# A new order for sign counts, filling products, the mixed chunk and the bias store in a two-layer decoder kernel

**Profile.** The page is one execution under the profiler, slowest core; times in us unless marked ns, Lnnn a source line. Parts: engine busy times, 40 slices in busy tenths (PEclk is TensorE's granted clock), DMA queues, the critical chain, the costliest instruction groups (busy, mean ns, idle before and its releaser), DMA issues.

```text
span 1041.3 us, 15136 instructions
## 1 busy us (share of the span) xinstructions
PE 982.8 (94%) x5706; PEld 799.6 (77%) x5706; DVE 630.5 (61%) x1080; ACT 525.8 (50%) x907; POOL 331.2 (32%) x428
## 2 busy tenths in 40 slices
PE   4998999999999899989999888999999999999997
PEld 3887789988877677767676666888888888888885
DVE  5312889959969781445444562665539394889252
ACT  6423677886755334544545463433437272766221
POOL 1310216546645422433131454110412222215200
PEclk8998999999999999999999998999999999999999
DMA  8243102201223323331010444221321111103152
GB/s 258 61 60 63 42 1 62 61 2 29 65 70 101 92 71 101 104 132 51 12 52 31 142 148 146 101 101 60 101 61 42 50 52 41 47 26 104 47 202 81
DMA packets 73919, 80.06 MB, mean 77 GB/s; under 512 B 5192, under 2 KB 58488, under 8 KB 73848
## 3 DMA queue, kind: packets, MB, share of 16 engines
q1 hardware_dynamic: 72576, 77.49, 23.7%
q10 hardware_dynamic: 1272, 1.62, 1.3%
HBM read 60.23 MB, written 18.35 MB: 75 GB/s over the span
## 4 chain that ended last, share of the span: by engine, by line
PE 67%; DVE 3%; ACT 3%; issue 2%; DMA 2%; POOL 1%; ACTq 0%; POOLq 0%; DVEq 0%
PE ps L1732 19%; PE ps L1734 19%; PE ps L1733 19%; PE ps L1981 3%; PE ps L1965 2%; PE ps L1917 1%; ACT pT L1103 1%; PE ps L1824 1%; DMA g_two<-gla_d 1%; ACT qkH L1086 1%; DVE qkL L1486 1%; PE ps L1912 1%; DMA gla_d<-g_two 1%; PE ps L2044 1%; PE ps L1825 1%
## 5 line engine op out<-in xcount | busy, mean ns | idle before, releaser
L1732 PE MATMUL ps<-hH,wH 128*128 128x512 f32 x384 | 157.3, 410 | 4.5 <-DVE qkL L1486 4.5
L1733 PE MATMUL ps<-hL,wH 128*128 128x512 f32 x384 | 151.2, 394 | 0.0
L1734 PE MATMUL ps<-hH,wL 128*128 128x512 f32 x384 | 151.1, 394 | 0.0
L1732 PE MATMUL ps<-h1H,w_slot_H 128*128 128x512 f32 x256 | 99.9, 390 | 0.0
L1734 PE MATMUL ps<-h1H,w_slot_L 128*128 128x512 f32 x256 | 99.8, 390 | 0.0
L1733 PE MATMUL ps<-h1L,w_slot_H 128*128 128x512 f32 x256 | 99.7, 390 | 0.0
L650 POOL TENSOR_TENSOR wL<-raw,wH 128x1024 fp32r<-128x1024 f32 x32 | 79.3, 2483 | 63.9 <-ACT wH L846 63.4
L1350 DVE TENSOR_SCALAR_CACHE_REDUCE junk<-score,cand 128x768 bf16<-128x768 f32 (+3 forms) x128 | 96.6, 809 | 1.1
L1732 PEld LDWEIGHTS ps<-hH,wH 128*128 128x128 f32 x384 | 73.0, 190 | 23.7 <-issue 9.9
L1734 PEld LDWEIGHTS ps<-hH,wL 128*128 128x128 f32 x384 | 72.9, 190 | 15.8
L1733 PEld LDWEIGHTS ps<-hL,wH 128*128 128x128 f32 x384 | 73.2, 191 | 13.2
(11 more groups left out here) (269 smaller groups left out, 2306.1 us busy)
## 6 DMA issues: line engine op xcount, KB each, us to landing
raw<-in_even_w_in SPq DMA_DIRECT2D x32, 512.0 KB, 4.2
xt<-in_x SPq DMA_DIRECT2D x16, 512.0 KB, 6.5
raw<-in_odd_w_in SPq DMA_DIRECT2D x16, 512.0 KB, 3.9
gate_d<-gst SPq DMA_DIRECT2D x16, 256.0 KB, 2.3
raw_row<-in_even_w_out SPq DMA_DIRECT2D x8, 512.0 KB, 3.3
x_d<-xt SPq DMA_DIRECT2D x8, 512.0 KB, 2.6
raw_row<-in_odd_w_out SPq DMA_DIRECT2D x8, 512.0 KB, 3.2
xt<-x_d SPq DMA_DIRECT2D x8, 512.0 KB, 4.8
```

The source lines that it names most:

```text
L1732: pe.matmul(dst, lH, rH, start=k == 0, stop=False)
L1733: pe.matmul(dst, lH, rL, start=False, stop=False)
L1734: return pe.matmul(dst, lL, rH, start=False, stop=k == nk - 1)
```

**Timings so far.**

| | us |
|---|---|
| time, median of 3 runs (lowest, highest) | 1041.27 (1038.85, 1043.87) |
| the profiled execution: its time, its span | 1043.11, 1041.3 |
| TensorE busy in the span | 982.8 |
| VectorE, ScalarE, GpSimd busy | 630.5, 525.8, 331.2 |
| TensorE busy in 80 to 100 us, granted clock | 16.82 of 20, 0.74 |
| TensorE busy in 580 to 600, 620 to 640 us | 16.04, 13.77 of 20 |
| TensorE's wait for the first low part of the mixed result (msL) | 3.5 |

**Task.**

```python
proj = h @ even_w_in[e]
(aq, ak, av, ag, iq, ik, iw, bq, bk, bv, bg, blr) = jnp.split(proj, even_pts, axis=-1)
# sparse attention, by blocks of 128 queries, 8 heads of 64
il = jnp.einsum('bthd,bsd->bths', qib, k_idx) * IDX_DIM ** -0.5
score = jnp.einsum('bth,bths->bts', wb, jax.nn.relu(il))
score = jnp.where(causal[None], score, -jnp.inf)
_, idx = lax.top_k(score, topk)                     # 256 keys of each query
bias = rel_table[t5_bucket(q_pos[None, :, None] - idx)]
logits = jnp.einsum('bthd,btkhd->bthk', qb, k_sel) * dh ** -0.5 + bias
p = jax.nn.softmax(logits, axis=-1)
a_out = jnp.einsum('bthk,btkhd->bthd', p, v_sel) * jax.nn.silu(ag)
# gated linear attention, chunks of 64
g_out = head_rmsnorm(gla_chunked(bq, bk, bv, log_a)) * jax.nn.silu(bg)
mix = jnp.concatenate([a_out, g_out], axis=-1) @ even_w_out[e]
x = x + rmsnorm(mix, post_norm[layer])
```

**Patch.** The mixed chunk's second half moves from the last to the third place of five, the copies of the index keys to partitions 64 to 127 are started then, and the bias store follows them instead of preceding the scores. The rectified scores get four buffers instead of two. The 64 sign sums get a new order: one beside each of 24 value tiles, all for block 6, twelve beside the keys, and two beside each of the first fourteen gate halves for block 7, the first of these directly behind the gate's sigmoid, ahead of the key copy `kn`. The parts of the next pair's projection are spread over all eight steps of a pair. The halves of the output weight are split one to two steps later, and TensorE waits for them one by one. Two masks and GLA steps change places on VectorE.

```diff
@@ -129,7 +129,7 @@
     rawm = at("rawm", [P, KD, P], F32, R1 + 40 * KB)
     mxH = at("mxH", [P, KD, P], F32R, R1 + 44 * KB)
     mxL = at("mxL", [P, KD, P], F32R, R1 + 48 * KB)
-    relu = at("relu", [P, 2, T], F32, R1 + 52 * KB)
+    relu = at("relu", [P, 4, T], F32, R1 + 44 * KB)
     iwblr = at("iwblr", [P, T], F32, R1 + 40 * KB)
     reltab = at("reltab", [BUCKETS, A_HEADS], F32, R3 + 32 * KB)
     nbt = at("nbt", [BUCKETS, 3 * P], F32, R3 + 33 * KB)
@@ -277,7 +277,7 @@
         return c % 4 if c < C_BQK else c % 2
 
     N_IQ = C_AV + 1
-    FIRST = [(c, hf) for hf in range(2) for c in range(N_IQ)]
+    FIRST = [(c, 0) for c in range(N_IQ)] + [(c, 1) for c in (0, 1, C_AV, 2, 3)]
 
     PRODUCTS = [("first", q) for q in range(2 * N_IQ)] + [("iw",)]
     PRODUCTS += [(name, i, t) for name, i in (("av", 0), ("av", 1), ("bv", 0)) for t in range(NT)]
@@ -323,11 +323,11 @@
         return turned, turned + 1, min(turned + 3, 15)
 
     SUMMED_BESIDE, DECAYED_BESIDE = (30, 37), (37, 42)
-    MASK_BESIDE = (46, 49, 55)
+    MASK_BESIDE = (46, 49, 55, 59)
     STATE_BESIDE = (49, 51, 57)
-    SIGNS_VALUE = [2, 1] * (3 * NT // 2)
-    SIGNS_KEYS = [2, 1, 2, 1, 2, 1, 2, 1]
-    SIGNS_GATES = [2] * 6 + [1] * 4 + [0] * 6
+    SIGNS_KEYS = [2, 1] * 4
+    SIGNS_GATES = [2] * 14 + [0] * 2
+    SIGN_ORDER = [1] * (3 * NT) + [1, 0, 1] * 4 + [0] * 28
 
     INDEXED = []
     for n in range(len(QBS) * PAIRS):
@@ -442,11 +442,13 @@
 
     parts = [(p, f, part) for p in range(PAIRS) for f in range(4) for part in range(4)][8:]
     FILLERS, ended = [], {}
-    for a, count in enumerate([4, 4, 2, 2, 2, 2, 0, 0] * 3 + [4, 4]):
+    for a, count in enumerate([4, 4, 2, 2, 1, 1, 1, 1] + [1, 3, 4, 2, 2, 2, 1, 1] * 2 + [1, 3, 4]):
         FILLERS.append(parts[:count])
         for p, f, part in parts[:count]:
             ended[p, f] = a
         parts = parts[count:]
+
+    WOE_STEP = (27, 28, 29, 30, 31, 32, 32, 33)
 
     def filler(a):
 
@@ -495,12 +497,12 @@
         sp.dma_start(rawm[:, :, 0:BQ - IK], w_even[:, :, IK:BQ]).then_inc(mixed_in, 16)
         sp.dma_start(rawm[:, :, IW_BLR_AT:IW_BLR_AT + RANK], w_even[:, :, BLR:BLR + RANK]).then_inc(mixed_in, 16)
         sp.dma_start(w2[IW_BLR_AT:IW_BLR_AT + RANK, :, :], even_gate_w2[0].rearrange("r (a c) -> r a c", a=2)).then_inc(w2_in, 16)
-        for c in range(3, 8):
+        for c in range(3, 7):
             load_raw(c)
-        sp.wait_ge(proj_free, low_count("first", 2 * N_IQ - 1))
+        sp.wait_ge(proj_free, low_count("first", FIRST.index((C_AV, 1))))
         sp.dma_start(ikH[64:P, :].bitcast(F32), ikH[0:64, :].bitcast(F32)).then_inc(ik_twice, 16)
         sp.dma_start(ikL[64:P, :].bitcast(F32), ikL[0:64, :].bitcast(F32)).then_inc(ik_twice, 16)
-        for c in range(8, C_AG + 3):
+        for c in range(7, C_AG + 3):
             load_raw(c)
 
         def store_gla(t):
@@ -659,7 +661,9 @@
 
         def settle_signs():
 
-            j, b = divmod(next(settles), len(SIGNED))
+            s = next(settles)
+            b = SIGN_ORDER[s]
+            j = SIGN_ORDER[:s].count(b)
             w, col = (SIGNED[b] + 1) * P, slice(BY_COUNT + b, BY_COUNT + b + 1)
             up_f, up_i, tried_b = bit_up_f[:, b, :], bit_up_i[:, b, :], tried[:, b:b + 1]
             pool.wait_ge(signs_summed[b], j + 1)
@@ -718,8 +722,7 @@
             for c in (8 + 2 * i, 9 + 2 * i):
                 low(c)
             for t in range(NT):
-                for n in range(SIGNS_VALUE[i * NT + t]):
-                    settle_signs()
+                settle_signs()
 
         pool.wait_ge(proj_full, nth_product("bqk", BQK_ORDER[0], 0))
         pool.memset(tri_f[:, :], 0.0).then_inc(pool_step, 1)
@@ -745,9 +748,11 @@
             for hf in range(2):
                 pool.wait_ge(proj_copied, copy_count("g", C_AG + i, hf))
                 pool.tensor_tensor(gst[:, hf, :], gst[:, hf, :], g_sig[:, :], ALU.mult).then_inc(silu_done, 1)
+                if SIGNS_GATES[2 * i + hf] > 1:
+                    settle_signs()
                 if hf:
                     low(C_AG + 2 + i)
-                for m in range(SIGNS_GATES[2 * i + hf]):
+                if SIGNS_GATES[2 * i + hf]:
                     settle_signs()
 
         def scale_gla(t):
@@ -791,8 +796,9 @@
                 for j in range(2):
                     if a == ended[p - 1, 2 + j] + 1:
                         low(C_PAIR + 2 * p + j)
-            if 26 <= a < 34:
-                low(C_WOE + a - 26)
+            for k in range(KD):
+                if a == WOE_STEP[k]:
+                    low(C_WOE + k)
         for t in range(1, NT):
             if t == 2:
                 low(C_ODD)
@@ -921,8 +927,6 @@
             if q == 3:
                 act.wait_ge(bias_sum, 1)
                 act.activation(brow[:, :], ps[0:A_HEADS, 7, 0:3 * P], ACT.Copy).then_inc(bias_row, 1)
-                act.wait_ge(bias_row, 1)
-                act.dma_start(bias_d, brow[:, :].unsqueeze(1).to_broadcast([A_HEADS, P, 3 * P])).then_inc(bias_out, 16)
             if q == 6:
                 high(4)
             if q == 7:
@@ -933,10 +937,10 @@
             for e in range(2):
                 n = QBS.index(qb) * A_HEADS + 2 * c + e
                 act.wait_ge(sc_full, n + 1)
-                if n >= 2:
-                    act.wait_ge(acc_done, n - 1)
+                if n >= 4:
+                    act.wait_ge(acc_done, n - 3)
                 b = IX_BANK[n % 3]
-                act.activation(relu[:, n % 2, 0:banks * w].rearrange("p (b w) -> p b w", b=banks),
+                act.activation(relu[:, n % 4, 0:banks * w].rearrange("p (b w) -> p b w", b=banks),
                                ps[:, b:b + banks, 0:w], ACT.Relu).then_inc(relu_done, 1)
 
         def values_out(name, s, t):
@@ -950,12 +954,13 @@
         def sum_signs():
 
             s = next(sums)
-            j, b = divmod(s, len(SIGNED))
+            b = SIGN_ORDER[s]
+            j = SIGN_ORDER[:s].count(b)
             qb, col = SIGNED[b], slice(BY_COUNT + b, BY_COUNT + b + 1)
             if s == 0:
                 act.wait_ge(cand_zero, 1)
             else:
-                act.wait_ge(signs_summed[(s - 1) % len(SIGNED)], (s - 1) // len(SIGNED) + 1)
+                act.wait_ge(signs_summed[SIGN_ORDER[s - 1]], SIGN_ORDER[:s].count(SIGN_ORDER[s - 1]))
             if j == 0:
                 act.wait_ge(diag_done, QBS.index(qb) + 1)
             else:
@@ -963,11 +968,15 @@
             act.activation(signs[:, 0:(qb + 1) * P], score_of(qb), ACT.Sign, bias=cand[:, col].bitcast(F32), scale=-1.0,
                            accum_out=cnt[:, col]).then_inc(signs_summed[b], 1)
 
-        act.wait_ge(bias_out, 16)
+        act.wait_ge(bias_row, 1)
+        act.wait_ge(ik_twice, 32)
+        act.dma_start(bias_d, brow[:, :].unsqueeze(1).to_broadcast([A_HEADS, P, 3 * P])).then_inc(bias_out, 16)
         for i, (name, a, b) in enumerate(INDEXED):
             if name == "score":
                 relus(a, b)
             else:
+                if b == NT - 2:
+                    act.wait_ge(bias_out, 16)
                 values_out(name, a, b)
             if i in (7, 11):
                 high(C_AV + 2 + (i == 11))
@@ -975,14 +984,12 @@
             high(c)
         for t in range(NT):
             values_out("av", 1, t)
-            for n in range(SIGNS_VALUE[t]):
-                sum_signs()
+            sum_signs()
         for c in (10, 11):
             high(c)
         for t in range(NT):
             values_out("bv", 0, t)
-            for n in range(SIGNS_VALUE[NT + t]):
-                sum_signs()
+            sum_signs()
         for c in (12, 13):
             high(c)
         for pr, g_l in ((0, g_a), (1, kdec[:, 1, :])):
@@ -1005,8 +1012,7 @@
                 act.activation(g_n0[:, :], g_n0[:, :], ACT.Ln, bias=onet).then_inc(ln_ready, 1)
             if t == 5:
                 act.activation(g_n1[:, :], g_n1[:, :], ACT.Ln, bias=onet).then_inc(ln_ready, 1)
-            for n in range(SIGNS_VALUE[2 * NT + t]):
-                sum_signs()
+            sum_signs()
 
         def exponents(pr):
             if pr:
@@ -1059,6 +1065,8 @@
             else:
                 act.wait_ge(decs_ready, 2)
             act.activation(g_sig[:, :], ps[:, q % 2, :], ACT.Sigmoid).then_inc(proj_copied, 1)
+            if SIGNS_GATES[i] > 1:
+                sum_signs()
             if hf:
                 high(c + 2)
             for t in range(NT):
@@ -1067,7 +1075,7 @@
             for t in range(NT):
                 if i == gla_at(t)[2]:
                     gla_result(t)
-            for m in range(SIGNS_GATES[i]):
+            if SIGNS_GATES[i]:
                 sum_signs()
         act.wait_ge(o_out, NT)
         act.activation(grms, gssq, ACT.Sqrt, bias=epst, scale=1.0 / B_VAL).then_inc(gla_root, 1)
@@ -1108,8 +1116,9 @@
             for p, f in ended:
                 if ended[p, f] == a - 1:
                     split_pair(p, f)
-            if 26 <= a < 34:
```

(26 more changed lines are left out.)

**Estimate beforehand.** TensorE is busy 983 of 1041 us, so only its 58 us idle and low-clock stretches can give time. Terms -3 -3 -2 +3.5 -4 make about -8.5 us: 1033 us, range 1026 to 1041.

**Effect.** Run time went up by 0.7%.

| | before | after |
|---|---|---|
| median of ten runs, us (lowest, highest) | 1041.44 (1038.48, 1043.87) | 1049.0 (1046.12, 1051.51) |
| ratio, 95% interval | | 1.007 [1.0054, 1.0086] |
| the profiled execution, us | 1043.11 | 1046.12 |
| TensorE busy, us | 982.8 | 983.9 |

The change costs 7.6 us. The profiled execution of after is the fastest of its ten and that of before lies above its median, so the two traces are only 3.0 us apart (spans 1044.3 and 1041.3): they show where time moved, and the medians how much.

The account below looks back on a forecast made before the run.

Parts of the forecast that it names:

- Start of the scores: Score entry: about 3 us less waiting, 3 from the clock, 2 from score buffers and one sign per value tile.
- the clock would no longer fall: Score entry: the slow stretch of about 10 us goes, returning 4 to 5 us at about 60%, counted as 3.
- Gate stage: Gate halves: a 1.1 us sign count before kn lengthens three TensorE waits by about 1.1 each, losing 3 to 4 us.
- Attention: Attention steps: spreading the clustered filling products returns 6 of 15 us of TensorE waits, less 2, so 4 gained.
- the late second product of each pair: Attention: the next pair's second product ends just one step before its first logits, costing 2 us.
- The last wait for the mixed result: End of attention: TensorE's final wait of 3.5 us for the mixed result stays.
- The late last mask: Gate stage: the last mask comes later, behind the thirteenth half, with little slack before the first pair results.
- The way to the other side: Clock falls anyway, sign counts and late mask cost 8 us, late products stall first logits: about 1047 us; slower 0.09.

**Why the prediction was wrong.**

The forecast was 1033 us, faster than before; measured were 1049.0 us, slower by 0.7%. The main cause: in the last eight steps of attention SyncE issued the gate loads for the GLA output behind rows of the output weight, and the change splits these rows one step later. With those gate loads alone issued earlier, the changed kernel took 1041.47 us: set against the kernel before on the same chip it is 0.3 us faster instead of 7.6 slower, so this alone is worth 7.9 us. The second cause is the order of signs and masks around the gate halves, 7.4 us: with the filling products and the steps of the output weight put back, the changed kernel still took 1040.1 us, where the kernel before with the start of the scores alone changed took 1032.63. Together they outweigh that start's true gain of 9.1 us.

- **Start of the scores, forecast at 8 us with the value tiles: right.** This part alone, still without the new signs at the value tiles, took 1032.63 us against 1041.76 before. The wait of 2.6 us went. That the clock would no longer fall, to which the forecast gave 60%, came true: it was 1.00 from 80 to 100 us in the profile of the changed kernel (0.81 and 0.68 before); with this part alone it came true in part, 0.83 in the first half and 1.00 in the second.
- **Gate stage, forecast at a loss of 3 to 4 us: right in mechanism, too small.** TensorE's waits for the key copy `kn` grew from 3.3 to 6.9 us, as the forecast of 1.1 us for each of three says. What it left out is the clock behind the waits: it was low once in the gate stage before and three times after, which by the granted clocks takes about 3.4 us more (an estimate). It also missed that VectorE now settles the ties of block 6, 4.5 us, ahead of a GLA mask and state. With both sign counts of a gate half moved behind the key copy the time fell by 3.4 us, and with the ties put back as well by another 2.6; only the two together are clear of noise.
- **Attention, forecast at a gain of 4 us: the step that failed.** The forecast summed TensorE's waits for transposed probabilities and for bank 0 and took 6 of 15 us back by spreading the filling products. The waits for probabilities fell by 1.0 us only, those for bank 0 by 1.6, while the late second product of each pair cost 6.4 instead of the 2 allowed for. So the spread filling gained nothing: even with the gate loads issued early it took 1041.47 us, against 1040.1 with the old filling and output weight. Above all the forecast never looked at the transfers. Each row of the output weight is issued only when an earlier one has been subtracted; in one queue with them stood the gates that TensorE needs in steps 29 and 30. There TensorE waited 4.3 us for them, and the 7 us behind ran at a clock of 0.53 instead of 1.00. This wait is in no row of before, where the same order of loads was just early enough. Whether the later split of the rows alone, without the spread filling, would have brought it was not measured.
- **The last wait for the mixed result, forecast to stay: right.** It was 3.5 us before and 3.4 after.
- **The late last mask, named as a risk: not seen.** TensorE's waits for the first pair results were no longer than before, at most 1.5 us.
- **The way to the other side** was put at 1047 us, near the measured time, but from the sign counts, the mask, the clock and the late products. The largest cause was not in it, so that its number came near is in part luck, and 0.09 was far too little for it.

Left open: with the gate loads early, the sign counts behind the key copy and the ties back, the changed kernel took 1036.15 us against 1042.13 before. That is 6.0 us faster, 3.1 short of the 9.1 us of the start of the scores alone. The first logits of the pairs waited 6.6 us in it, and 28 instead of 16 sign counts stand among its gates; neither was taken away alone.

**What to carry to other kernels.**

When work moves to a later step, follow what is released by it into the transfer queue: a load that waits holds up every load behind it in that queue, also one that could go at once (7.9 us here), so put loads with nothing to wait for ahead of those that wait. A small instruction set ahead of a copy for which TensorE waits can cost more than its own length: here 3.6 us of longer waits came with about 3.4 us of low clock. A bundle of changes is best timed part by part: here a gain of 9.1 us lay under losses of 16.7.

**What was not expected of the hardware.**

The clock was also low where TensorE shows no idle time. Eight products of 16 rows for the GLA gates took 4.94 us after the change, and the next products of 256 columns 0.41 us until 195 us, then 0.28; before, they took 3.70 us and the next products 0.28. In the timeline of after:

```profile
186.00 4.94 PE L1869 MATMUL ps<-iwblr,w 16*128 16x512 f32 x8
...
193.81 0.41 PE L1741 MATMUL ps<-wL,hH 128*128 128x256 f32 x1
...
195.36 0.28 PE L1740 MATMUL ps<-wH,hH 128*128 128x256 f32 x1
```

It differs between executions that run the same instructions there: in 190 to 200 us the granted clock was 0.74 in the profile of the changed kernel and 1.00 in that with filling and output weight put back, which differ only later. Their first gate half started at 267.0 and at 264.0 us, and in the profiles of all six kernels that are alike up to there, between 264.0 and 270.6. So a stage can move by 3 us or more from one execution to the next, and the median of ten runs, not one pair of traces, gave the size of the loss.
